# Mixer of a streaming encoder: a new order of loads, maps, turns and kernels

### What does this kernel compute?

```python
def s5_mixer(u, lambda_re, lambda_im, log_step, b_re, b_im, c_re, c_im, d_skip, w_glu):
    ...
    lam = lax.complex(jnp.minimum(lambda_re.astype(f32), -1e-4), lambda_im.astype(f32))
    step = jnp.exp(log_step.astype(f32))[:, None]
    lam_bar = jnp.exp(lam * step)
    b_bar = ((lam_bar - 1.0) / lam)[:, :, None] * b
    ...
    bu = jnp.einsum('blgh,gph->blgp', ug, b_bar)
    a = jnp.broadcast_to(lam_bar, (1, seq_len, S5_GROUPS, S5_STATE))
    _, states = lax.associative_scan(_ssm_combine, (a, bu), axis=1)
    y = jnp.einsum('blgp,ghp->blgh', states, c).real.reshape(bsz, seq_len, D_MODEL)
    y = y + d_skip.astype(f32) * u32
    g = jax.nn.gelu(y).astype(u.dtype)
    val, gate = jnp.split(g @ w_glu, 2, axis=-1)
    return val * jax.nn.sigmoid(gate)

def reference(x, meta, s5_norm, ...):
    h = jnp.concatenate([jnp.broadcast_to(meta.astype(x.dtype)[None], (bsz, N_META, D_MODEL)), x], axis=1)
    ...
            h = h + s5_mixer(rms_norm(h, s5_norm[i]), ...)
    ...
```

### What was edited?

Nothing in what is computed changes. The order on each engine does, and with it some loads:

- SyncE loads the B matrices between the two halves of the input. It fetches the kernels of blocks 0 to 3 one by one, and those of 4 to 7 between the gelu rows. The second load of the input (`stream_in`) comes as eight loads by features, each of 512 token rows by 128 features, in place of four by tokens; it starts once outputs(3) are in their bank, and its pieces lie between the gelu trips.
- SyncE takes 4 of a block's 8 gelu row sets, ScalarE the other 4 (5 and 3 before).
- ScalarE and TensorE take input maps and phases before most of the kernels. The mirrored phases and the decay planes are made in two parts, and the states wait for the part they use.
- VectorE makes bbar before the reciprocal of the first norm.
- GpSimd makes output map 6 before input map 6, and output map 7 before input map 7.
- kernels(6) and kernels(7) run behind outputs(2) and outputs(3), where they ran behind outputs(3) and outputs(5).
- The first pair of gated columns takes the second half of its contraction tile by tile, the two columns in turn; the transposes of the stream wait for the features in two halves.

```diff
-SP_ROWS = 5
+SP_ROWS = 4
...
-        ORDER = "w0 g0 w1 g1 w2 g2 w3 g3 w4 g4 w5 y0 g5 y1 w6 y2 w7 y3 g6 y4 y5 g7 y6 y7"
+        ORDER = "w0 g0 w1 w2 w3 g1 w4 g2 w5 g3 y0 g4 y1 g5 y2 g6 w6 y3 g7 w7 y4 y5 y6 y7"
...
+            input_in(0)
+            input_in(1)
             for r, b in enumerate((s5_b_re, s5_b_im)):
                 dma(brow[r][0:PAIRS].rearrange("p s h -> p (s h)"), b[0].rearrange("(q t) s h -> q (t s h)", t=2)
                     ).then_inc(b_in, 16)
+            input_in(2)
+            input_in(3)
...
-            def stream_in(n):
-                dma(xt[:, n * D:(n + 1) * D], x[0, n * P:(n + 1) * P, :]).then_inc(xt_in, 16)
-
+            def stream_in(k):
+                dma(xt[:, :].rearrange("p (n d) -> p n d", n=4)[:, :, k * P:(k + 1) * P],
+                    x[0].rearrange("(n p) d -> p n d", p=P)[:, :, k * P:(k + 1) * P]).then_inc(x_in[k // 4], 16)
+
+            for b in range(4):
+
+                sp.wait_ge(first_full, U_FULL + b)
+                kernel_in(b)
             sp.wait_ge(first_full, U_FULL + 7)
-            for b in range(5):
+            for b in range(4, 8):
+                gelu_in(b - 4)
                 kernel_in(b)
...
+            for k in range(4, 6):
                 gelu_in(k)
-            dma(xt_meta[0:META, :], meta).then_inc(xt_in, 16)
-            for n in range(4):
-                stream_in(n)
+
+            bank_wait(sp, "y3b")
+            dma(xt_meta[0:META, :], meta).then_inc(x_in[0], 16)
+            stream_in(0)
+            stream_in(1)
+            gelu_in(6)
+            stream_in(2)
+            stream_in(3)
+            gelu_in(7)
+            for k in range(4, KD):
+                stream_in(k)
...
+            def mirror(half):
+                q16 = slice(half * PAIRS // 2, (half + 1) * PAIRS // 2)
+                run(before(0)[:, q16], after(0)[:, q16], ACT.Copy)
+                run(before(1)[:, q16], after(1)[:, q16], ACT.Copy, scale=-1.0)
+                run(before(2)[:, q16], after(1)[:, q16], ACT.Copy)
+                run(after(2)[:, q16], after(1)[:, q16], ACT.Copy, scale=-1.0).then_inc(turns_ready, 1)
+
+            def decay(first, last):
+                run(rhot[:, first:last, 1:NV], rho[:, first:last, None].to_broadcast([P, last - first, NV - 1]), ACT.Copy
+                    ).then_inc(rhot_ready, 1)
...
             additions(4)
             outputs(2)
-            input_map(7)
+            kernels(6)
+            input_map(6)
             additions(5)
             outputs(3)
-            kernels(6)
+            kernels(7)
+            input_map(7)
             additions(6)
             outputs(4)
             additions(7)
             outputs(5)
-            kernels(7)
             outputs(6)
             outputs(7)
...
                     for q in range(2):
                         pe.wait_ge(z_ready, 7 + q)
-                        column(q, (0, KD - 1), ((1, 0), (0, 0))[q])
-                    column(0, (KD - 1, KD), (0, 2))
-                    column(1, (KD - 1, KD), (0, 1))
+                        column(q, (0, KC), ((1, 0), (0, 0))[q])
+                    for k in range(KC, KD):
+                        for q in range(2):
+                            column(q, (k, k + 1), ((0, 2), (0, 1))[q])
...
-            pe.wait_ge(xt_in, 16 * 5)
             for k in range(KD):
+                if k % 4 == 0:
+                    pe.wait_ge(*((x_in[0], 48 + 16 * 5), (x_in[1], 32 + 16 * 4))[k // 4])
                 stream(k)
...
-                if b == 0:
-                    dve.wait_ge(turns_ready, 1)
-                    dve.wait_ge(rhot_ready, 1)
+                dve.wait_ge(turns_ready, 1 if b < 4 else 2)
+                dve.wait_ge(rhot_ready, 1 if b < 2 else 2)
                 dve.wait_ge(v_full, b + 1)
...
             for b in range(6):
                 output_maps(b)
+            output_maps(6)
             pool.wait_ge(bbar_ready, 1)
             input_maps(6)
+            output_maps(7)
             input_maps(7)
-            output_maps(6)
-            output_maps(7)
```

More of the change, by code:

```diff
@@ L287, in trunk @@
     craw = [at(f"craw{r}", Z_SPL + W_AT[r] * P, KD * S)[:].rearrange("p (e s) -> p e s", e=KD) for r in range(2)]
[L288 to L291, removed]
+    bbar_all = at("bbar", Z_SPL + W_AT[2] * P, 2 * PAIRS * HC)[:].rearrange("p (r q h) -> p r q h", r=2, q=PAIRS)
+    bpad_all = at("bpad", Z_SPL + W_RAW, 4 * PAIRS * HC)[:].rearrange("p (r q g h) -> p r q g h", r=2, q=PAIRS, g=2)
+    bbar, bpad = ([t[:, r] for r in range(2)] for t in (bbar_all, bpad_all))
     zc = Zone(Z_C, C_COLS)
@@ L354, in trunk @@
         act_chain, dve_chain, pool_chain = sem("act_chain"), sem("dve_chain"), sem("pool_chain")
-        consts_set, par_in, rows_in, crow_in, b_in, c_in, g5_in, xt_in = (
-            sem(n) for n in ("consts_set", "par_in", "rows_in", "crow_in", "b_in", "c_in", "g5_in", "xt_in"))
+        consts_set, par_in, rows_in, crow_in, b_in, c_in, g5_in = (
+            sem(n) for n in ("consts_set", "par_in", "rows_in", "crow_in", "b_in", "c_in", "g5_in"))
         x_in = [sem(f"x_in{n}") for n in range(2)]
@@ L476, in _, with input_in @@
             dma(xc[0:2, :], meta.rearrange("(c t) d -> c (t d)", t=T)).then_inc(x_in[0], 16)
-            for n in range(4):
+            def input_in(n):
                 cols = slice(n * T // 4 * D, (n + 1) * T // 4 * D)
                 dma(xc[2:NC, cols], x[0].rearrange("(c t) d -> c (t d)", t=T)[:, cols]).then_inc(x_in[n // 2], 16)
+            input_in(0)
+            input_in(1)
             for r, b in enumerate((s5_b_re, s5_b_im)):
@@ L510, in gelu_in @@
                 gelu_rows(sp, k, range(SP_ROWS))
-            def stream_in(n):
-                dma(xt[:, n * D:(n + 1) * D], x[0, n * P:(n + 1) * P, :]).then_inc(xt_in, 16)
+            def stream_in(k):
[4 more added lines that the diff above has]
+                kernel_in(b)
             sp.wait_ge(first_full, U_FULL + 7)
-            for b in range(5):
+            for b in range(4, 8):
+                gelu_in(b - 4)
                 kernel_in(b)
[L518 to L526, removed]
-                gelu_in(k)
-            dma(xt_meta[0:META, :], meta).then_inc(xt_in, 16)
-            for n in range(4):
-                stream_in(n)
+            for k in range(4, 6):
+                gelu_in(k)
+            bank_wait(sp, "y3b")
[8 more added lines that the diff above has]
+                stream_in(k)
             def two_streams(w, start, turns, other, base):
@@ L669, in conv_rows, with sink_rows @@
                 act.wait_ge(first_full, CONV_FULL)
+                run(conv_w[:, :], ROWS[:, 7 * KD:7 * KD + 12 * KF], ACT.Copy).then_inc(first_copied, 1)
+            def sink_rows():
+                act.wait_ge(crow_in, 32)
                 for half in range(2):
@@ L674, in conv_rows @@
                             sinkrow[part, :].rearrange("p (a b) -> p a b", b=2)[:, :, half ^ other], ACT.Copy)
-                run(conv_w[:, :], ROWS[:, 7 * KD:7 * KD + 12 * KF], ACT.Copy).then_inc(first_copied, 1)
             def squares(t):
@@ L705, in kernels @@
                 run(kern[b % 2][:, TH - HC:], in_bank(name)[:, 0:TH], ACT.Copy).then_inc(kern_ready, 1)
-                kernel_out(b)
             def padded_b():
@@ L710, in padded_b @@
                 act.wait_ge(bbar_ready, 1)
[L711 to L714, removed]
+                for g2 in range(2):
+                    part = slice(g2 * S, (g2 + 1) * S)
+                    ins = run(bpad_all[part, :, :, g2, :], bbar_all[part], ACT.Copy)
                 ins.then_inc(bpad_ready, 1)
@@ L758, in _ @@
             run(ssq5[0:NC, :], ssq5[0:NC, :], ACT.Sqrt, scale=1.0 / D, bias=eps[0:NC, :]).then_inc(ssq5_ready, 1)
+            conv_rows()
             act.wait_ge(rst5_ready, 1)
@@ L762, in _ @@
                     scale=rst5[0:NC, t:t + 1]).then_inc(xn_ready, 1)
-            conv_rows()
-            padded_b()
+            act.wait_ge(xn_ready, T)
+            input_map(0)
             input_copy(0)
             input_copy(1)
-            act.wait_ge(xn_ready, T)
-            input_map(0)
+            padded_b()
             kernels(0)
-            turns(0)
+            input_map(1)
+            kernel_out(0)
             input_copy(2)
             input_copy(3)
-            input_map(1)
-            kernels(1)
-            turns(1)
+            turns(0)
+            input_map(2)
             input_copy(4)
             input_copy(5)
-            input_map(2)
-            kernels(2)
+            turns(1)
+            input_map(3)
             input_copy(6)
             input_copy(7)
-            turns(2)
-            input_map(3)
-            kernels(3)
[L785 to L790, removed]
+            mirror(0)
+            act.wait_ge(first_full, B_FULL)
+            decay(0, 8)
+            kernels(1)
+            kernel_out(1)
+            input_map(4)
+            kernels(2)
+            kernel_out(2)
+            input_map(5)
+            kernels(3)
```

(33 more changed lines are left out.)

### Where does the old version spend its time?

One profiled execution on the slowest core, in us unless ns is written; L12 is line 12 of the kernel. 1 busy time (PEld: TensorE's weight loads), 2 busy tenths in 40 slices (PEclk: granted clock), 3 DMA queues, 4 the chain that ended last, 5 costly groups with the idle time before them and its releaser, 6 DMA issues.

```text
span 1183.2 us, 28327 instructions
## 1 busy us (share of the span) xinstructions
PE 1113.8 (94%) x10546; PEld 1092.3 (92%) x10546; DVE 496.9 (42%) x853; ACT 485.6 (41%) x880; POOL 639.7 (54%) x540
## 2 busy tenths in 40 slices
PE   4576899999999999999999999999999999999996
PEld 3465799999999999999999899999999999999996
DVE  6988121254444444311115777435444444421111
ACT  5843233344444444423324555444444444432222
POOL 4993055555555555664545454765555555565451
PEclk7698899999999999999999999999999999999998
DMA  7065433323333333333223343223333333333321
GB/s 152 21 142 135 140 106 91 89 81 89 89 89 90 91 90 90 99 99 98 86 73 84 91 101 83 82 79 106 91 89 89 96 86 93 101 108 90 96 60 71
DMA packets 218326, 110.51 MB, mean 93 GB/s; under 512 B 33207, under 2 KB 215367, under 8 KB 217943
## 3 DMA queue, kind: packets, MB, share of 16 engines
q1 hardware_dynamic: 212327, 105.68, 32.2%
q10 hardware_dynamic: 5938, 3.99, 1.1%
HBM read 103.31 MB, written 6.32 MB: 93 GB/s over the span
## 4 chain that ended last, share of the span: by engine, by line
PE 87%; DVE 5%; DMA 3%; ACT 2%; SPq 1%; issue 1%; POOL 0%; ACTq 0%; DVEq 0%
PE slot L1208 81%; DMA brow<-in_s_b_im 1%; PE slot L1347 1%; PE slot L1398 1%; PE slot L1399 1%; DMA xt<-in_x 1%; DVE slot L1639 1%; PE slot L1377 1%; PE slot L1129 0%; DVE slot L1637 0%; DVE zst L1647 0%; SPq L457 0%; DVE zprod L1635 0%; PE slot L1123 0%; DVE slot L1644 0%
## 5 line engine op out<-in xcount | busy, mean ns | idle before, releaser
L1945 POOL TENSOR_TENSOR w_lo<-raw,w_hi 128x512 fp32r<-128x512 f32 (+2 forms) x312 | 430.3, 1382 | 435.7 <-ACT w_hi L624 422.8
L624 ACT ACTIVATE w_hi<-raw 128x512 fp32r<-128x512 f32 (+2 forms) x308 | 202.8, 662 | 402.5 <-PE slot L1208 394.7
L1208 PE MATMUL slot<-xa_hi,w_hi 128*128 128x264 f32 (+1 forms) x1472 | 298.6, 284 | 0.9 <-DVE xa_lo L1700 0.9
L1208 PE MATMUL slot<-xa_hi,w_lo 128*128 128x264 f32 (+1 forms) x1472 | 298.4, 284 | 0.0
L1208 PE MATMUL slot<-xa_lo,w_hi 128*128 128x264 f32 (+1 forms) x1472 | 298.2, 284 | 0.0
L1208 PEld LDWEIGHTS slot<-xa_hi,w_hi 128*128 128x128 f32 x1472 | 229.0, 189 | 1.2 <-issue 1.1
L1208 PEld LDWEIGHTS slot<-xa_lo,w_hi 128*128 128x128 f32 x1472 | 228.3, 189 | 0.0
L1208 PEld LDWEIGHTS slot<-xa_hi,w_lo 128*128 128x128 f32 x1472 | 227.8, 189 | 0.0
L1208 PE MATMUL slot<-act_hi,w_hi 128*128 128x264 f32 (+1 forms) x704 | 141.7, 282 | 0.0
L1208 PE MATMUL slot<-act_lo,w_hi 128*128 128x264 f32 (+1 forms) x704 | 141.5, 282 | 0.0
L1208 PE MATMUL slot<-act_hi,w_lo 128*128 128x264 f32 (+1 forms) x704 | 141.2, 282 | 0.0
(11 more groups left out here) (285 smaller groups left out, 1482.9 us busy)
## 6 DMA issues: line engine op xcount, KB each, us to landing
raw<-in_ffn_w_up SPq DMA_DIRECT2D x176, 256.0 KB, 2.9
raw<-in_ffn_w_down SPq DMA_DIRECT2D x32, 384.0 KB, 3.3
raw<-in_ffn_w_down SPq DMA_DIRECT2D x32, 320.0 KB, 3.0
raw<-in_s_w_glu SPq DMA_DIRECT2D x32, 256.0 KB, 2.8
toep<-kern_scratch SPq DMA_DIRECT2D x64, 64.0 KB, 2.7
raw<-in_w_q SPq DMA_DIRECT2D x16, 256.0 KB, 3.3
raw<-in_w_o SPq DMA_DIRECT2D x16, 256.0 KB, 3.1
gelu_scratch<-x_raw ACTq DMA_DIRECT2D x8, 264.0 KB, 2.7
```

Of the source, the lines that this page charges most:

```text
L624: run(buffer_of(w_hi_all, buf, nk), buffer_of(raw_all, buf, nk), ACT.Copy).then_inc(hi_done, 1)
L1208: ins = mm(slot[dst][:, half, 0:b - a], w, xx[:, k, a:b], start=k == 0 and n == 0, stop=k == nk - 1 and n == 2)
L1945: tt(buffer_of(w_lo_all, buf, nk), buffer_of(raw_all, buf, nk), f32(buffer_of(w_hi_all, buf, nk)), ALU.subtract).then_inc(lo_done, 1)
```

### How long did it take before?

| what | before |
|---|---|
| median of three runs | 1188.58 us |
| profiled execution | 1184.95 us |
| its span | 1183.2 us |
| busy: PE, DVE, ACT, POOL | 94%, 42%, 41%, 54% |
| first slab product of the gated unit starts | 124.04 us |
| second pair of columns starts | 147.94 us |
| PE busy in 110:120, 120:130, 130:140 us | 4.85, 8.72, 8.72 us |
| granted clock in the same stretches | 0.50, 0.74, 1.00 |

### Faster or slower?

Run time went down by 1.0%.

The kernel after takes 1173.89 us (median of three runs, 1173.3 to 1175.57) against 1188.58 us before: a ratio of 0.9896, 95% interval 0.9869 to 0.9924, or 1.0% less. The profiled execution took 1173.89 us with a span of 1172.1 us, 11.1 us under the span of the kernel before; the medians lie 14.7 us apart. The runs of before spread more than those of after.

The account below looks back on a forecast made before the run. The prediction took TensorE to be full behind 147.94 us, so moving that point is the gain: 10 us from outputs(7) plus 2.3 from the first gated pair, about 12 of 1188.6, giving 1176 us, 8 in 10 between 1169 and 1184.

Parts of the forecast that it names:

- two outputs earlier: End of the mixer: kernels(7) move up, their HBM trip leaves the path, outputs(7) follow the states; outputs(7) end 10 us earlier.
- The earlier start of the states: Mixer states: the first start at 60 in place of 66.74 us, but the last end near 109, only 2 us earlier.
- GpSimd's last map: GpSimd's maps end at 95.49 us in either order; input map 7, now last, starts the states of block 6 near 98.
- predicted end of the outputs: End of the mixer: outputs(7) still take 5.15 us and end near 114, 10 us earlier.
- The gated pair: First gated pair and wait for the stream, 15.5 us before: 2.3 us less.
- the stream's wait: Wait for the stream at the first gated pair: 1.28 us that should go.
- the columns: First gated pair: taking the columns tile by tile saves about 1 us.
- The transposes and the split: Between first and second gated pair, 139.54 to 147.94 us: they keep their 8.4 us.
- The slower way: Strided stream loads and input map 7 delay gelu rows over 12 us, TensorE at half clock: some 1195 us; slower 0.04.
- the second pair's start: The 147.94 us point behind which TensorE is full: 10 + 2.3, about 12 us earlier.

### Why was the prediction right, and where a term of it was off?

The forecast was 1176 us, 1169 to 1184, with faster by over 0.5% at 0.86; measured were 1173.89 us.

**The main cause of the gain is that block 7's kernel, the Toeplitz matrix that goes out to HBM and back, left the end of the mixer.** The prediction named this. Before, its product started at 105.72 us and TensorE waited 5.15 us for its load, up to 118.89. In the kernel after, the last outputs start at 112.48 us. With this product and its load alone put back behind outputs(5) in the changed kernel, the time went from 1173.89 to 1184.07 us, a wait of 7.38 us for the load came up, and the second pair of gated columns, behind which TensorE is full, started at 148.37 us in place of 137.31. With the trip of the last two kernels alone moved forward in the old kernel (products, maps, and the place of their loads in SyncE's list) the time fell to 1178.83 us, against 1186.99 in the same session, and the second pair started at 143.06 us in place of 147.94. Most of what is left of the gain is the order of the first gated columns (below).

In the kernel after the trip has left the end by little: the last part of the load lands at 111.93 us, the states are ready at 111.19, and the last outputs wait until 112.48 for neither, but for ScalarE, which empties their bank at 112.23. With four of the six products of each of GpSimd's last two output maps left out, the states of block 6 came 3.05 us earlier, but the load still landed only at 112.06 us, behind SyncE's own issues, and the time stayed at 1173.19 us.

**Where the load stands in its queue.** The prediction spoke of kernels(7) being "two outputs earlier" and did not price SyncE's order. With the product alone moved up in the old kernel the time was 1185.24 us (ratio 0.9978, 0.9954 to 1.0002), no clear gain: kernel 7 lay in HBM at 106.16 us, but SyncE issued its load only at 116.11 us, behind the rows of the gelus of blocks 3 and 4 and the load of kernel 6. The change moved the load as well, so the forecast did not suffer, but the reasoning left out a necessary half.

**The earlier start of the states is spent, as forecast, and a little more than that.** The estimate of 60 us for the first states was 60.72. The prediction then had GpSimd's last map hold block 6 until about 98 and the states end 2 us earlier, near 109. Block 6 started at 100.14 and the states ended at 111.19 us, against 111.13 before: nothing earlier. This term was mis-sized by 2 us. The additions of blocks 3, 4 and 5 were already late by 0.33, 1.14 and 1.31 us, since TensorE's list per block had grown, but what block 6 waited for was input map 7. It was ready at 96.30 us, 0.8 later than forecast, and took TensorE another 3.6 us of transposes and additions (96.36 to 99.92), where the forecast left 2.5, at a mean granted clock of 0.68 between 95 and 100 us. What the head start is worth in the new order stays open. With the first phases and decay planes put so late that the states start 10.0 us later, it takes 1181.71 us, but that run delayed them 4 us beyond where they were before and had a lower clock in its trace. And with the trip alone moved forward in the old kernel the states started at 68.71 us and no wait for the additions came up.

**The clock was left out, and it made up for that.** The prediction let the last outputs keep their 5.15 us. They took 3.11: the granted clock was 0.50 (1.2 GHz) in that stretch before, and 1.00 (2.4 GHz) after, with waits of 1.02 us. Before, it was at 0.50 for the outputs of block 6 already, behind 2.11 us of idle, and stayed there behind the next 5.15. With the product put back (a wait of 7.38 us) and with those products of GpSimd left out (2.84 us) they took 5.14 us again. But in the run with the states delayed they also took 5.14 us, behind a wait of only 1.02 us, so a long wait in front is not the only way to the half clock. In the traces compared, 2.04 us of the gain are clock, and the predicted end of the outputs near 114 was 115.59.

**The gated pair: the right sum from wrong parts.** The forecast was 2.3 us (1.28 for the stream's wait, about 1 for the columns), the measured gain 2.17. But with the old order of columns alone put back, the first pair took 17.72 us in place of 13.33 and the kernel 1179.55 us, 5.7 more. The new order of columns is worth about 4 us in the trace, four times the forecast, because the operand of the pair arrives later relative to its start: in the kernel after, its last tile is there 11.1 us behind the first product (126.66 against 115.59), before 9.5 (133.58 against 124.04). One part of that is seen in the chain of waits of the kernel after:

```profile
116.46 4.32 DMA gelu_scratch<-x_raw
```

That is block 7's gelu on its way to HBM. Before, the same write took 2.06 us:

```profile
124.91 2.06 DMA gelu_scratch<-x_raw
```

Now the stream's loads are in flight beside it, and from 108 to 126 us the DMA engines moved 214 GB/s on average where they had moved 96. The Trainium skill's page "DMA: Bandwidth & Descriptors", section "Issuing engines are not separate DMA queues", says that transfers started by ScalarE and SyncE run on the same 16 DMA engines and interleave; the traces agree: this write took 2.06 or 2.07 us in the four of the eight kernels in which no stream load was in flight beside it, and 3.12 to 4.60 us in the other four. One of the first four has the new stream loads too, but those issued so far had landed by 126 us, ahead of its write at 127.44. That the loads are the whole cause is still not shown, as no run took them away alone, and with the product alone moved up in the old kernel, block 3's write took 4.41 us, though no stream load had been issued by then. The stream's wait did go: its transposes start at 128.92 us right behind the pair.

**What was right as it stood.** The transposes and the split kept their 8.4 us (8.39). The slower way, strided loads and a stall on input map 7 that delay the gelu trips by over 12 us, did not come: TensorE waited 0.76 us for the map, the last gelu's write took 2.3 us longer, and what that cost was covered by the order of the columns.

**The sum.** 12.3 us were forecast for the second pair's start, 10.63 came there, 11.1 in the span of the profiled executions, and 14.7 between the medians. That the time came within 2.1 us of the forecast is in part luck: the point behind which TensorE is full moved 1.7 us less than forecast, and 3.6 us came from elsewhere. The two largest parts nearly add up by the medians: 8.2 us for the trip alone in the old kernel, and 5.7 us for the columns, taken from the new one. With all of the change but the columns the kernel took 1179.55 us, no less than with the trip alone (1178.83), so all that the change has beside the trip and the columns gains no more than it costs. The new columns in the old kernel were not run; there the transposes waited for the stream until 139.54 us in any case.

The 3.6 us between the spans and the medians are not explained by the traces compared here. In a session with 25 runs of the kernel before, they lay from 1183.52 to 1192.75 us, with mean granted clocks from 0.971 (1185.1 us) down to 0.956 (1192.75 us), while the three runs of the kernel after lay within 2.3 us at 0.972 to 0.975; the profiled execution of before, at 0.971, was one of the quicker ones. A clock that falls more often in the old kernel would give such a gap, but whether the new order makes the kernel steadier was not tested. Against the 1186.59 and 1186.99 us of the kernel before in the later sessions the gain would be 12.7 and 13.1 us.

### What carries over to other kernels?

When a result has to make a trip through HBM, ask three things of it, not one: when its product runs, when its write runs, and what stands ahead of its load in the queue of the engine that issues it. Count the issues in that queue as well: eight parts of a kernel and four sets of rows a block, at some 0.43 us each, kept SyncE issuing without a gap from 80 to 108 us. Before speeding up the chain that ends last, look at how far behind it the next one ends: here states, load and bank came ready within 1.04 us, and 3 us taken from the states moved nothing. An idle stretch of TensorE in front of small products can cost twice, once as the wait and once as slower products behind it.

### What did the runs show of the hardware?

The price of the half clock for one block of outputs is very even: 3.11 us at a granted clock of 1.00 and 5.14 or 5.15 us at 0.50, over five kernels. When it is paid was the surprise. Behind waits of 2.84, 5.15 and 7.38 us the whole block ran at 0.50 (with the 5.15 us the clock had been there before the wait); behind 1.90 us it took 4.47 us, partly at each level; and behind 1.02 us it ran at full clock in the kernel after and at 0.50 in the kernel with the delayed states. There the clock had fallen for the block of outputs before, from 116.36 us on, also behind 1.02 us, though TensorE had been busy for 4.76 of the five microseconds ahead of 115 us at a clock of 1.00. Executions of one kernel differ in this as well: 25 of the kernel before had mean clocks between 0.956 and 0.971, and times 9 us apart.
